# A two-layer hybrid trunk on one core: third and fourth projection tile moved ahead of the adaLN blocks that followed the second

### What is the reference?

```
def even_mixer(xm, w_in, conv_w, hy_w1, hy_b1, hy_w2, hy_b2, hy_w3, hy_freq, hy_d, b_gate, ...):
    u = xm @ w_in                                   # 1024 x 3600
    y_hy = hyena_mixer(u[..., :3 * HY_W], ...)
    q, k, v, o = (u[..., base + i * ML_W: base + (i + 1) * ML_W] for i in range(4))
    gates = u[..., base + 4 * ML_W:] + b_gate
    ...
def hyena_filters(L, w1, b1, w2, b2, w3, freq):
    h = sin(fr[0] * (z @ w1 + b1))
    h = sin(fr[1] * (h @ w2 + b2))
    h = (h @ w3) * decay                            # the taps
    return h / sum(abs(h))                          # magnitudes, then normalised
...
s_sh1, s_sc1, s_g1, s_sh2, s_sc2, s_g2 = adaln(c, w_ada[layer], b_ada[layer])
hs = modulate(rmsnorm(xs, norm1_g[layer]), s_sh1, s_sc1)
```

### What was edited?

In the stream, the third and fourth projection tile follow the second at once; adaLN blocks 4 and 5 come behind the fourth and the fifth, and blocks 6 to 12 move one half tile on. TensorE's program follows: the first turns of rows stand between half blocks 4 to 6, half blocks 8 and 9 no longer precede the first projection, the third projection precedes the taps' products, and the magnitude sums follow the fifth projection. ScalarE's and VectorE's splits move along. The idle products ahead of the first projection go from 26 to 22.

```diff
         put_in(columns(w_in, base_q, TW)[0])
-        put_ada(4)
-        put_ada(5)
         for i in range(1, 4):
             put_in(columns(w_in, base_q + TW * i, TW)[0])
-            if i < 3:
-                put_ada(5 + i)
+            if i > 1:
+                put_ada(2 + i)
+        BETWEEN = [(0, 0), (1, 0), (1, 1), (2, 0), (2, 1), (3, 0), (4, 0)]
         PAIR_COLUMNS = (base_v, 0, HW, 2 * HW, base_o)
         for i, c0 in enumerate(PAIR_COLUMNS):
             for h, t in enumerate(halves(w_in, c0)):
                 put_in(t)
-                if h == 0:
-                    put_ada(8 + i)
+                if (i, h) in BETWEEN:
+                    put_ada(6 + BETWEEN.index((i, h)))
...
# ScalarE
             filter_sines(0)
+            high(IN[2])
             filter_sines(1)
-            high(IN[2])
             take_proj(1, two_heads(qT, 0))
             high(IN[3])
+            take_proj(2, two_heads(qT, 1))
+            high(IN[4])
             eng.wait_ge(f_tap, 1)
             for r in range(2):
                 sc.activation(mags[:, r, :], taps[:, 2 * r, :], ACT.Abs)
                 sc.activation(magb[:, r, :], taps[:, 2 * r + 1, :], ACT.Abs).then_inc(f_abs, 1)
-            take_proj(2, two_heads(qT, 1))
-            high(IN[4])
...
# VectorE
             filter_args(0)
+            low(IN[2])
             eng.wait_ge(turned, 4)
             v_.tensor_copy(selq, bc(C("quad", ROWS), P)).then_inc(sel_ok, 1)
             filter_args(1)
-            low(IN[2])
+            low(IN[3])
...
             ins.then_inc(f_tap, 1)
+            low(IN[4])
             link(v_.memset(rowq[:, 4:8, :], 0.0))
-            magnitudes(0)
-            magnitudes(1)
-            low(IN[3])
...
-            low(IN[4])
+            magnitudes(0)
+            magnitudes(1)
             eng.wait_ge(ld_h2, 16)
             normalised(0)
             low(IN[5])
...
# TensorE
-            ada(2)
-            turn_rows(0)
+            ada_half(4)
+            turn_half(0, 0)
+            ada_half(5)
+            turn_half(0, 1)
+            ada_half(6)
             eng.wait_ge(idr_ok, 1)
-            ada_half(6)
-            idle_products(1, 5)
+            idle_products(1, 4)
             ada_half(7)
             idle_products(1, 3)
             ada_cols(0)
-            idle_products(1, 13)
-            ada_half(8)
-            idle_products(1, 5)
-            ada_half(9)
+            idle_products(1, 15)
...
             proj(1, IN[1], None)
...
-            ada(5)
+            proj(2, IN[2], None)
...
-            ada(6)
-            proj(2, IN[2], None)
+            proj(3, IN[3], None)
+            ada(4)
+            proj(4, IN[4], None)
             eng.wait_ge(pz, 6)
             for r in range(2):
                 eng.wait_ge(f_sum, r + 1)
                 mm(bank[6 + r][:, :], ones[:, :], mags[:, r, :], True, True).then_inc(f_mm, 1)
-            proj(3, IN[3], None)
-            ada(7)
-            proj(4, IN[4], None)
+            ada(5)
             mixer_half(5, 0)
-            ada(8)
+            ada(6)
...
             mixer_half(7, 0)
-            ada(9)
+            ada(7)
...
             mixer_half(7, 1)
+            ada(8)
...
             mixer_half(9, 0)
-            ada(10)
+            ada(9)
...
             mixer_half(9, 1)
+            ada(10)
```

### What did one profiled run look like?

The page is one execution under the profiler, slowest core; times in us unless marked ns, Lnnn a source line. Parts: engine busy times, 40 slices in busy tenths (PEclk is TensorE's granted clock), DMA queues, the critical chain, the costliest instruction groups (busy, mean ns, idle before and its releaser), DMA issues.

```text
span 1337.0 us, 16115 instructions
## 1 busy us (share of the span) xinstructions
PE 1286.3 (96%) x6217; PEld 1016.1 (76%) x6217; DVE 1017.7 (76%) x978; ACT 826.8 (62%) x962; POOL 88.9 (7%) x94
## 2 busy tenths in 40 slices
PE   5999998999999989999999999999999999999986
PEld 1676656788886777788888888888888888888875
DVE  0584787544446864689898888898888898888897
ACT  2444364544445374677777777777777777777763
POOL 1102100000001000000000000000000000000282
PEclk9999999999999999899999999999999999999999
DMA  9979979866656654499999999999999999999992
GB/s 349 343 268 288 354 233 301 298 217 218 218 182 216 201 166 151 157 319 372 372 379 367 354 379 376 375 377 358 368 378 377 378 375 346 379 378 375 386 371 84
DMA packets 291189, 413.89 MB, mean 310 GB/s; under 512 B 15533, under 2 KB 223688, under 8 KB 291044
## 3 DMA queue, kind: packets, MB, share of 16 engines
q1 hardware_dynamic: 282048, 391.23, 84.0%
q0 software_dynamic: 5520, 17.36, 4.0%
q10 hardware_dynamic: 3540, 4.21, 0.9%
HBM read 404.09 MB, written 5.55 MB: 306 GB/s over the span
## 4 chain that ended last, share of the span: by engine, by line
PE 82%; DVE 7%; DMA 6%; ACT 3%; issue 1%; SPq 1%; POOL 0%; DVEq 0%; ACTq 0%
PE bank L2031 79%; DMA raw<-in_w_ada 3%; DVE w_lo L571 3%; PE bank L2387 2%; DMA raw<-in_ev_w_in 1%; ACT w_hi L564 1%; PE bank L2087 1%; ACT arena L1258 1%; SPq L694 1%; DMA raw<-in_moe_w 1%; DMA Gb<-gate_rows 0%; DVE sml L1801 0%; DVE arena L1381 0%; DMA gate_rows<-stage 0%; DVE x L1728 0%
## 5 line engine op out<-in xcount | busy, mean ns | idle before, releaser
L571 DVE TENSOR_TENSOR w_lo<-raw,w_hi 128x2048 fp32r<-128x2048 f32 (+1 forms) x238 | 548.2, 2305 | 152.9 <-ACT w_hi L564 143.1
L564 ACT CAST w_hi<-raw 128x2048 fp32r<-128x2048 f32 (+1 forms) x238 | 451.7, 1899 | 118.1 <-PE bank L2031 75.5
L2031 PE MATMUL bank<-w_hi,x_hi 128*128 128x512 f32 x1072 | 429.7, 401 | 4.7 <-DVE w_lo L571 2.5
L2031 PE MATMUL bank<-w_hi,x_lo 128*128 128x512 f32 x1072 | 419.1, 391 | 0.0
L2031 PE MATMUL bank<-w_lo,x_hi 128*128 128x512 f32 x1072 | 417.5, 389 | 0.0
L2031 PEld LDWEIGHTS bank<-w_hi,x_hi 128*128 128x128 f32 x1072 | 201.4, 188 | 48.4 <-issue 5.5
L2031 PEld LDWEIGHTS bank<-w_hi,x_lo 128*128 128x128 f32 x1072 | 201.2, 188 | 44.4
L2031 PEld LDWEIGHTS bank<-w_lo,x_hi 128*128 128x128 f32 x1072 | 201.9, 188 | 38.7 <-issue 0.2
L571 DVE TENSOR_TENSOR w_lo<-arena,w_hi 128x2048 fp32r<-128x2048 f32 x88 | 203.7, 2314 | 32.8 <-ACT w_hi L564 32.4
L564 ACT CAST w_hi<-arena 128x2048 fp32r<-128x2048 f32 x88 | 168.6, 1916 | 29.5 <-PE bank L2031 28.9
L2031 PE MATMUL bank<-w_hi,g_hi 128*128 128x512 f32 x440 | 172.5, 392 | 6.5 <-DVE g_lo L1683 6.5
(11 more groups left out here) (314 smaller groups left out, 914.1 us busy)
## 6 DMA issues: line engine op xcount, KB each, us to landing
raw<-in_moe_w SPq DMA_DIRECT2D x352, 512.0 KB, 6.1
arena<-in_moe_w SPq DMA_DIRECT2D x176, 512.0 KB, 6.1
raw<-in_w_ada SPq DMA_DIRECT2D x88, 512.0 KB, 6.7
raw<-in_ff_w SPq DMA_DIRECT2D x66, 512.0 KB, 4.5
raw<-in_ev_w_in SPq DMA_DIRECT2D x28, 512.0 KB, 7.9
raw<-in_at_w_qkv SPq DMA_DIRECT2D x12, 512.0 KB, 5.2
raw<-in_ev_w_out SPq DMA_DIRECT2D x8, 512.0 KB, 4.7
Gb<-gate_rows POOLq DMA_DIRECT2D x8, 512.0 KB, 5.3
```

What stands on the lines that cost most here:

```text
L564: nc.scalar.copy(w_hi[t % SPL][:, c], place[:, c]).then_inc(hi_ok, 1)
L571: nc.vector.tensor_tensor(w_lo[t % SPL][:, c], raw_slot(n)[0][:, c], w_hi[t % SPL][:, c].bitcast(F32), ALU.subtract).then_inc(lo_ok, 1)
L2031: return pe.matmul(out, lhsT, rhs, start=start, stop=stop)
```

### What were the times without the change?

| | |
|---|---|
| time, median of 3 runs | 1340.38 us (1338.95 to 1342.03) |
| the profiled execution: time, span | 1338.81 us, 1337.0 us |
| TensorE busy | 1286.3 us, 96% |
| VectorE busy | 1017.7 us, 76% |
| ScalarE busy | 826.8 us, 62% |
| DMA, mean over the span | 310 GB/s |
| the chain that ended last | PE 82%, DVE 7%, DMA 6%, ACT 3% |

### Did it help?

The kernel now needs 1.8% more time.

The changed kernel takes 1364.22 us (median of 4 runs, 1360.64 to 1364.82) against 1341.2 us before (median of 4 runs): a ratio of 1.0175 with a 95% interval of 1.0158 to 1.0192, or 23 us more. The profiled execution's span is 1363.0 us against 1337.0.

What follows compares the result with a forecast made beforehand. TensorE, busy for 96% of the span, was taken to bound the kernel, the front being held by VectorE; 3.84 us of postponed adaLN work less 0.25 us gave +3.6 us, so 1344.0 us, range 1339.5 to 1349.0.

Steps and rivals of the forecast that it cites:

- The wait for the first value half: Front: VectorE normalises the first filter, then makes the low part; half begins near 84.5 after about 6 us idle.
- The first two waits: Front, TensorE: waits for an adaLN block's weights (1.66 us, at 60.41) and the fourth weight tile's low part (1.01 us, at 70.14) should go.
- two blocks' work, 3.84 us: By the first value half two adaLN blocks fewer are done: 2 x 1.92 us of TensorE work is left for later.
- may add some: After the front: transfers that start later may add an unsized amount; waits before the second value half give some back.

### Why was the prediction wrong: the direction held, the size was a sixth of the measured one?

The forecast was 1344.0 us, 3.6 us slower than before, with a range up to 1349.0; measured were 1364.2 us, 23 us slower.

**Main cause.** From the first half of the first Hyena part to the first half of the third, the change puts an adaLN block behind every half tile of the load stream, where there was one per two half tiles. (By the diff, blocks 6 to 10 move on by one to four tiles, while 11 and 12 keep their places; "blocks 6 to 12 move one half tile on" is not exact.) Weights go through a ring of four buffers, so a load is issued when the tile four places earlier is done with. With one block per pair, the period is four tiles, and a second half tile takes the buffer of the second half tile before it, which is free once split. With a block per half tile, the period is three, and it waits for an adaLN half block that TensorE comes to much later. The second halves of the second and third Hyena part were issued at 119.5 and 149.3 instead of 110.0 and 128.8, each within 0.2 us of the end of such a block on TensorE, and landed 12.4 us later (8.8 and 11.9 before the change); TensorE stood still for 4.46 and 6.51 us and worked on at half clock. With one block per two half tiles put back, in load order and program alike, the kernel took 1348.3 us: 16.0 of the 23 us, though single runs lay between 1344.8 and 1356.8.

**The wait for the first value half was forecast right.** VectorE normalises the first filter (6.9 us) before it makes that half's low part (2.3 us), and with the sums of the filter's magnitudes moved, it can start only behind the fifth projection. A start near 84.5 after an idle stretch of about 6 us was expected; 84.76 and 6.63 us were measured. Its price was small: with the two magnitude sums alone put back ahead of the fifth projection the kernel took 1359.7 us, 4.6 us less, since that half's weights landed no earlier than 77.

**The first two waits went as forecast.** TensorE no longer waits for an adaLN block near 60 or for the fourth weight tile near 70. With one block per two half tiles and the two sums both put back, so that the early tiles, the first turns of rows between adaLN half blocks and two adaLN blocks put off to the end remain, the kernel took 1343.4 us, a ratio of 1.0024 (1.0010 to 1.0039): the part that was to gain costs some 2 us. In its trace it is 0.7 us ahead of the kernel before near 194, and falls behind at a wait for an adaLN half block (5.87 us at 230 instead of 2.89 at 228); why that wait is longer is not shown. So, by medians, the 23 us are 16.0 for the blocks behind every half tile (1364.2 less 1348.3), 4.8 for the sums (1348.3 less 1343.4), and 2.1 for the rest (1343.4 less the 1341.3 of the kernel before in that comparison; it took 1341.0 to 1341.3 in all of these). With the spread of the 1348.3, the first two shares are known to some 4 us.

**The step that failed** is the prediction's sentence that two blocks' work, 3.84 us, "is left for a stretch in which it had no gaps" and that later transfers "may add some". The stretch from 100 to 190 was taken to stay as it was, 89.2 us of work in 90, though the same diff changed its load order; with the change TensorE worked 78.8 us there. A term put at "some" was 16 us. What the forecast did count, the wait and the two blocks left over, is at most some 7 us where 3.6 were forecast (1348.3 against 1341.0, which still holds a wait of 3.41 us for a late half tile). The diff lists the moved blocks; what was not done is to count four places back in the new stream and ask when that buffer comes free.

**A second term was missing: the clock.** Behind each of the three long waits the granted clock is 0.50, that is 1.2 instead of 2.4 GHz, for 4 to 9 us of work, and the first product takes 0.79 us (or 2.07 in the middle) instead of 0.50 (1.12). With those waits filled with idle products, the results awaited no more than 1 us earlier, the kernel took 1356.1 us, 8.1 us less. In its trace the stretches behind the three waits account for 1.8, 0.7 and 2.2 us; most of the rest comes at the later wait for an adaLN half block, which was 2.56 us instead of 4.67. That the fillers shortened it is not shown, so what these rows show for the clock behind the three waits is some 4 to 5 us. This is no third share beside the 16.0 and 4.8 us but is contained in them. The Trainium skill, "TensorE: Matmul & The Clock Gate", section "Part 1: The HAM clock gate", says that throttled is the default state and that activity releases it; the traces here agree, with 0.50 behind the first wait and 1.00 where it was filled.

**Two explanations fell.** From 40 to 100 us the changed kernel moved 4.7 MB less than the one before, and in the 90 us after that the DMA engines had been busy 0.95 of the time even before the change, so postponed bytes looked like the cause. But with 4.2 MB of adaLN weights left out in that stretch it took 1362.6 us, and the first late half tile was issued at 119.6 and landed at 132.6, no earlier than in the changed kernel (119.5 and 131.9). Nor is it a matter of which tile is first in the ring: with half tiles and blocks loaded in pairs, and the programs left as changed, it took 1365.6 us, and TensorE waited for the blocks instead, 6.45 and 3.76 us.

**Open.** With the row-shift copies cut to an eighth, the kernel took 1354.2 us and the first late half tile landed within 9 us of its issue; the second still needed near 12. It needed 11.9 in the kernel before, too, so the change made its issue late and not its landing long; no run here shows what the 12 us consist of. The Trainium skill, "DMA: Bandwidth & Descriptors", section "Issuing engines are not separate DMA queues", says that transfers issued by SyncE, ScalarE and GpSimd run on the same 16 engines and interleave; the first half tile agrees with that (12.4 us beside the copies, 9.0 with the copies cut, 8.8 in the kernel before, where they started only 7.6 us after its issue). Why the load order alone left waits in place, while order and program together removed them, was not taken apart further.

### What carries over to other kernels?

In a ring of n buffers, count n places back from every tile of the new order and ask which engine frees that buffer and when; a period of the stream that fits the ring lets each kind of tile wait for its own kind. Price a new wait of TensorE with the work at half clock behind it as well (here 0.7 to 2.2 us for waits of 4.5 to 6.6), and not with its own length alone. When work is moved from a stretch with waits to one without, forecast that stretch anew, its loads first, and don't carry over its old "no gaps".

### What did the runs show of the hardware that was not expected?

- Filling three waits of TensorE (6.63, 4.46, 6.51 us) with products that nobody reads made the kernel 8.1 us faster, though each awaited result came less than 1 us earlier; the granted clock behind the first went from 0.50 to 1.00. Some 4 to 5 us of this lie behind these waits.
- The first late half tile (1 MB) landed 12.4 us after its issue when row-shift copies of near 1 MB started on GpSimd's queue within 1.1 us of it, and after 9.0 us when these were cut to 16 of 127 rows; halving the adaLN weight loads around it changed nothing (13.0 us from issue to landing).
